# The second output half as seven quarter-size products instead of full row tiles, in a one-core float32 encoder layer

## The chip, the cores and the metric

The kernel runs on one core of a Trainium2 chip. The metric is the device time of one execution in microseconds (us): the median of 3 runs of the kernel before is 2171.01 us (2168.22 to 2172.7). Engines are named as in the profile: PE is TensorE (PEld its weight loads), DVE is VectorE, ACT is ScalarE, POOL is GpSimd, SP is SyncE, which here only starts DMA transfers.

## The reference, cut to what matters

The layer normalizes 1152 rows of 2048 numbers (1024 prompt rows and 8 streams of 16 rows), projects them, mixes them by sparse attention (first 1024 columns) and by a gated short convolution (last 1024 columns), and sends both through one output projection. The end of it is what the change touches:

```python
def _merge(x, attn, ga, conv, gb, w_out, g_post):
    z = jnp.concatenate([attn * jax.nn.silu(ga), conv * jax.nn.silu(gb)], axis=-1)
    return x + _rmsnorm(jnp.einsum('bte,ed->btd', z, w_out), g_post)
```

`z` is 1152 x 2048, `w_out` 2048 x 2048, all in float32. The norm needs the sum of squares of a whole row of 2048 results before any of them can be finished.

## The kernel before, in words

**Three passes for one product.** Each float32 operand is split into a high part (`hi`, a copy to the type float32r, by ACT) and a low part (`lo`, the remainder, a subtraction). A product is hi·hi + hi·lo + lo·hi, so every tile costs three matmuls. For a weight operand of 128 x 1024 numbers, ACT makes `w_hi` (`split_high`) and, in everything after the first half of the input projection, POOL makes `w_lo` (`split_low`, L1224). There are three places for such pairs (`RING`), and five places `w_raw` for raw weights, which SP fills by DMA (`load_weights`).

**Stages.** Group A (512 prompt rows and the 128 stream rows) goes through the input projection by a 2x2 scheme of seven products (`PAIR_OPS`; the low parts are made by DVE there). Group B (512 prompt rows) follows, 46 tiles by plain products, with the attention steps strewn between (`placement`, `SIDE`). Then the output: half A is four row tiles of 128 rows, half B five (the stream rows and the last four tiles). Each half goes over the 2048 output columns in four passes of 512 (`PAIRS`), and in a pass over the 2048 inner numbers by 8 weight operands. Work is laid out by slots: 8 slots to a tile, 4 slots to a weight operand. In `out_gemm` (L1349 ff.) one weight operand is followed by 24 matmuls of 512 columns in half A, by 30 in half B. Each result of 128 x 512 is multiplied by `g_post` on DVE (`product_out`, L2169, reads PSUM), squared and summed on ACT (L1702). Half A goes to a scratch tensor `z_og`; its rows are finished (`FIN`, L2337: times the inverse root plus the residual) during half B. Half B is finished at the very end.

**Order of the work around the change.** Every engine runs its own list in order and waits by semaphores. During the last pass of half A the rows of `z` for half B come in by DMA in pieces of 128 x 512 (L894), ACT copies their high part and DVE subtracts the low part (`z_high`, `z_low`, tiles `act_parts`), two pieces to each weight operand. ACT may split weight operand o only when PE is through with operand o-3; POOL follows ACT; PE follows POOL.

**The end of group A's input projection.** The raw rows for group B are scaled on DVE (`xb_scale`, L2011), copied on ACT and subtracted on DVE (`xb_low`, L1888). The eight sums that put the last seven products together (`combine`, L2031) stand among them. PE's first product of group B (`gemm`, L1339) waits for all of these sums, and for the low part of inner piece k only when it comes to k.

Of the kernel before, what the change touches and what calls it, by code (L numbers as in the profile page):

```python
# [95 lines left out]
OPS = OPS_A + 2 * (NT - NP)  # L96
# [125 lines left out]
def z_loads(slot):
# [6 lines left out]
    c, late = divmod(slot + 7 - Z_B, 4)  # L229
    return [(1, 2 * c), (1, 2 * c + 1)] if 0 <= c < KT // 2 and not late else []  # L230


def ended(slot):
# [4 lines left out]
    return [(n, i) for i in SHARE[TILES[n][0]][s - 4]]  # L238
# [51 lines left out]
def round_steps(b):  # L290
# [10 lines left out]
SPILLED_BY = {"IK": ("kiwi", 0), "QI": ("qi", 7), "QS": ("qi", 7), "KK": ("k", 1), "VV": ("v", 1), "QQS": ("ga", 7),  # L301
              "FIN": ("o", KT - 1)}
# [199 lines left out]
def timetable():  # L502
    side = placement()
    late = SLOTS * (OUT_B + 1)
    for i, step in enumerate([("RMS", "A")] + [("FIN", i) for i in range(4)]):
        side.setdefault(late + 3 * (i > 0) + 16 * max(i - 1, 0), []).append(step)
    side[TAIL] = [("RMS", "B")] + [("FIN", i) for i in range(4, 9)]
    return side


SIDE = timetable()
# [14 lines left out]
LOADING = ("IK", "QI", "QS", "IKS", "KK", "VV", "QQ", "QQS", "KS", "SS", "FIN")  # L526


def released_by(step):
# [26 lines left out]
    if kind == "FIN":  # L556
        return same[max(n - 1, 0):n]
# [1977 lines left out]
```

## Time and profile before

| | |
|---|---|
| runs | 2168.22, 2171.01, 2172.7 us |
| the profiled execution | 2172.03 us |
| its span, first to last instruction | 2170.2 us |
| PE busy | 2108.8 us, 97% |
| POOL busy | 456.8 us, 21% |
| last matmul of the program | ends at about 2150.9 us |

The profiled execution lies 1.0 us above the median. Its own time is 1.8 us more than its span. Times in the rows are microseconds from the start of the span. A row of the timeline gives the start, the duration, the engine, the line, the operation with its output and inputs, shapes, and how many instructions are merged (x3); in brackets the idle time before it and what ended it. A row of the windows gives a stretch, its length, the busy time of PE, PEld, DVE, ACT and POOL with their instruction counts, the granted clock of PE (1.00 is 2.4 GHz, 0.50 is 1.2 GHz), the share of DMA time and the GB/s.

### The profile page before, as it was taken

Reading aid. Unit: us, or ns where it says so; the run is one execution under the profiler, and the core shown is the slowest. Engines: PE = TensorE matmul, PEld = TensorE weight load, DVE = VectorE, ACT = ScalarE, POOL = GpSimd, SP = SyncE. Lnnn points to the kernel's source line nnn. Section 1 sums busy time; section 2 is a strip of 40 time slices with the busy share of each in tenths; the row PEclk is TensorE's granted clock in tenths of the full one; section 3 lists DMA queues with packets and bytes.
Section 4 is the critical chain, followed back from the end, with each engine's and each line's share of the span. In section 5 each row is a group of like instructions: output and inputs, shape, how many; then the busy total and the mean of one; then the engine's idle time right before and its main releaser. Section 6 shows DMA issues by size and latency. Waiting matters only on the chain.

```text
span 2170.2 us, 29575 instructions
## 1 busy us (share of the span) xinstructions
PE 2108.8 (97%) x11309; PEld 1850.4 (85%) x11309; DVE 1550.6 (71%) x2328; ACT 843.3 (39%) x1208; POOL 456.8 (21%) x201
## 2 busy tenths in 40 slices
PE   6999999999999989999999999999999999999996
PEld 5899999999999988788887777788788787888885
DVE  8877778888888877988586777899996544252003
ACT  8543333333333444334444244543324344332221
POOL 0000000000000023333333332234344222343331
PEclk9999999999999999999999999999999999999998
DMA  6443322223223446445355443322334432367233
GB/s 258 150 153 104 128 105 84 94 85 111 87 84 104 152 151 137 151 136 167 98 167 165 128 155 96 115 97 97 115 103 157 137 110 89 129 220 258 97 117 136
DMA packets 167676, 283.56 MB, mean 131 GB/s; under 512 B 43376, under 2 KB 97648, under 8 KB 166768
## 3 DMA queue, kind: packets, MB, share of 16 engines
q1 hardware_dynamic: 167536, 281.67, 39.7%
q8 instruction: 91, 1.49, 0.3%
q14 instruction: 49, 0.40, 0.1%
HBM read 240.05 MB, written 41.56 MB: 130 GB/s over the span
## 4 chain that ended last, share of the span: by engine, by line
PE 86%; DVE 9%; issue 1%; ACT 1%; DMA 1%; SPq 0%; DVEq 0%; ACTq 0%
PE ps L1272 33%; PE ps L1339 25%; PE ps L1372 18%; PE ps L1393 5%; PE ps L1442 2%; DVE isc L2206 2%; DVE top L2205 2%; PE ps L1245 2%; PE ps L1509 1%; DVE w_lo L1888 1%; DVE o_nat L2337 1%; DVE isc L2193 0%; DVE act_parts L1888 0%; ACT w_hi L1541 0%; PE ps L1489 0%
## 5 line engine op out<-in xcount | busy, mean ns | idle before, releaser
L1224 POOL TENSOR_TENSOR w_lo<-w_raw,w_hi 128x1024 fp32r<-128x1024 f32 x186 | 454.2, 2442 | 1674.6 <-ACT w_hi L1541 1674.6
L1272 PE MATMUL ps<-xop,w_hi 128*128 128x320 f32 x3424 | 757.7, 310 | 26.2 <-DVE w_lo L1888 17.5
L1339 PE MATMUL ps<-act_parts,w_hi 128*128 128x512 f32 x1952 | 619.0, 398 | 5.5 <-issue 5.5
L1272 PEld LDWEIGHTS ps<-xop,w_hi 128*128 128x128 f32 x3424 | 574.9, 189 | 28.5 <-DVE w_lo L1888 23.0
L1541 ACT ACTIVATE w_hi<-w_raw 128x1024 fp32r<-128x1024 f32 x338 | 357.7, 1059 | 604.0 <-PE ps L1372 195.9
L1272 PE MATMUL ps<-xop,w_lo 128*128 128x320 f32 x1712 | 530.3, 310 | 0.0
L1339 PEld LDWEIGHTS ps<-act_parts,w_hi 128*128 128x128 f32 x1952 | 362.1, 188 | 89.7 <-issue 8.5
L1339 PE MATMUL ps<-act_parts,w_lo 128*128 128x512 f32 x976 | 386.7, 396 | 0.0
L1372 PE MATMUL ps<-w_hi,act_parts 128*128 128x512 f32 x1024 | 338.1, 398 | 1.8 <-ACT nat L1702 1.8
L1272 PEld LDWEIGHTS ps<-xop,w_lo 128*128 128x128 f32 x1712 | 323.2, 189 | 0.0
L1372 PEld LDWEIGHTS ps<-w_hi,act_parts 128*128 128x128 f32 x1024 | 193.4, 189 | 48.6 <-ACT nat L1702 2.2
L1339 PEld LDWEIGHTS ps<-act_parts,w_lo 128*128 128x128 f32 x976 | 183.7, 188 | 44.1
L1372 PE MATMUL ps<-w_lo,act_parts 128*128 128x512 f32 x512 | 203.5, 398 | 0.0
L1888 DVE TENSOR_TENSOR w_lo<-w_raw,w_hi 128x1024 fp32r<-128x1024 f32 x152 | 185.5, 1221 | 17.8 <-ACT w_hi L1541 16.4
L2205 DVE MAX8 top<-isc 128x8 f32<-128x384 f32 (+6 forms) x209 | 183.0, 876 | 5.8 <-DVE nat L2145 0.8
L2206 DVE MATCH_REPLACE8 isc<-top,isc 128x384 f32<-128x384 f32 (+6 forms) x209 | 180.0, 861 | 0.0
L2031 DVE TENSOR_TENSOR ev<-ev,ps 128x320 f32<-128x320 f32 x240 | 108.1, 484 | 71.5 <-PE ps L1272 54.3
L2169 DVE TENSOR_TENSOR o_nat<-ps,gbc 128x512 f32<-128x512 f32 x20 | 13.8, 692 | 146.9 <-PE ps L1372 146.9
L1372 PEld LDWEIGHTS ps<-w_lo,act_parts 128*128 128x128 f32 x512 | 96.7, 189 | 22.9
L2193 DVE SCALAR_TENSOR_TENSOR isc<-ps,wi_nat,isc 128x384 f32<-128x384 f32 (+5 forms) x90 | 85.6, 951 | 36.3 <-ACT ps L1724 29.2
L1888 DVE TENSOR_TENSOR pt_lo<-ps,pt_hi 128x512 fp32r<-128x512 f32 x72 | 49.8, 691 | 83.0 <-ACT pt_hi L1541 81.8
L1541 ACT ACTIVATE w_hi<-w_sum 128x1024 fp32r<-128x1024 f32 x61 | 64.5, 1057 | 111.5 <-PE ps L1272 101.7
(196 smaller groups left out, 2031.9 us busy)
## 6 DMA issues: line engine op xcount, KB each, us to landing
w_raw<-in_w_in SPq DMA_DIRECT2D x244, 512.0 KB, 4.6
w_raw<-in_w_out SPq DMA_DIRECT2D x64, 512.0 KB, 5.1
conv<-in_x_prompt SPq DMA_DIRECT2D x16, 512.0 KB, 5.5
conv<-z_mix SPq DMA_DIRECT2D x28, 256.0 KB, 3.8
qraw<-z_qi SPq DMA_DIRECT2D x24, 256.0 KB, 4.4
x<-in_x_a SPq DMA_DIRECT2D x8, 640.0 KB, 9.5
out<-o_nat SPq DMA_DIRECT2D x10, 512.0 KB, 3.2
qraw<-z_q SPq DMA_DIRECT2D x16, 256.0 KB, 3.0
```

What stands on the lines that cost most here:

```text
L1224: nc.gpsimd.tensor_tensor(w_lo[:, r], weight_source(h), w_hi[:, r].bitcast(F32), ALU.subtract).then_inc(sem_w_lo, 1)
L1245: return nc.tensor.transpose(out, in_, ident[0:in_.shape[0], 0:in_.shape[0]])
L1272: last = nc.tensor.matmul(ps[:, bank, 0:HALF_A], wt[:, o % RING, k], xop[:, u, part, k], start=(start and k == 0 and wt is w_hi and part = ...
L1339: last = nc.tensor.matmul(ps[:, bank, 0:T_B], wt[:, r, k % 8], a[:, k], start=(k == 0 and wt is w_hi and a is act_hi), stop=(k == KT - 1 a ...
L1372: last = nc.tensor.matmul(out_place(pair, i), a, out_weights(wt, h)[:, k], start=(kk == 0 and part == 0), stop=(kk == KT - 1 and part == 2))
L1393: last = nc.tensor.matmul(ps[:, bank + x, 0:c], lhs, rhs[:, c * x:c * (x + 1)], start=(i == 0), stop=(i == len(operands) - 1))
L1541: return nc.scalar.activation(out, in_, ACT.Copy)
L1888: return nc.vector.tensor_tensor(out, x, hi.bitcast(F32), ALU.subtract)
L2031: nc.vector.tensor_tensor(out, out, ps[:, BANK[p, i], 0:HALF_A], op).then_inc(sem_cmb, 1)
L2193: ins = nc.vector.scalar_tensor_tensor(out=like(isc), in0=v, scalar=wi, in1=like(isc), op0=ALU.mult, op1=ALU.add)
L2205: link(nc.vector.max(top8[:], isc[:, 0:w]))
L2206: link(nc.vector.match_replace(isc[:, 0:w], top8[:], isc[:, 0:w], NEG_TAKEN))
```

## The change

Half A and everything before it stay, but for one reordering on DVE. Of half B's five row tiles, four (rows 512 to 1023 of `z`'s columns in scratch) are computed as a 2x2 block scheme: rows in two blocks of 256, inner numbers in two halves of 1024, output columns of a pass in two halves of 256. Seven products of blocks take the place of eight. Each is 2 row tiles x 8 inner pieces x 3 parts = 48 matmuls of 256 columns. The fifth row tile ("t") stays plain, 48 matmuls of 512 columns a pass.

- A pass has four sets (q = 0 to 3), each with four weight operands ("kinds"). Kinds 0 and 1 are raw weights; they serve t and the products p1, and p2 and p3's raw part. Kinds 2 and 3 hold sums of weights, made by DVE (`out_weight_sums`: four sums of 128 x 512 a set). For kind 3 the sum is written where `w_lo` will stand.
- In the fourth pass the raw kinds of all sets come first, then kind 2 of all sets, then kind 3.
- The row blocks need sums as well: `quarter_sums` (4 on DVE), `quarter_high` (8 copies on ACT), `quarter_low` (8 subtractions on DVE) for each of four quarters. Three quarters are made during the last pass of half A, the fourth at the start of half B. Their data come in five large DMAs, issued at one point (`load_quarters`).
- Products are put together by 7 additions a pass on DVE, which read PSUM (`add`), and the gain is multiplied on afterwards, in SBUF (`pair_gain`).
- Half A's rows are finished in 16 pieces of 512 columns with their DMAs on ACT's queue; half B's in 20 pieces, tile 4 first, then tiles 0 and 1, then 2 and 3.
- At the end of group A's input projection, three `xb_scale` move behind two `combine`, and six `xb_low` behind the last `combine`.

```diff
+OUT_OPS = ([(c, q, kind) for c in range(LAST_C) for q in range(QUARTERS) for kind in range(4)]
+           + [(LAST_C, q, kind) for q in range(QUARTERS) for kind in range(2)]
+           + [(LAST_C, q, kind) for kind in (2, 3) for q in range(QUARTERS)])
+PRODUCTS = {0: (("p1", "a11", 0),), 1: (("p2", "a12", 0), ("p3", "s4", 1)), 2: (("p5", "s1", 0), ("p6", "s2", 1)),
+            3: (("p7", "s3", 0), ("p4", "a22", 1))}
+def sum_step(g):
+    c, q = divmod(g, QUARTERS)
+    return (4 * g - 2, 4 * g + 1) if c < LAST_C else (16 * LAST_C + 5 + q,) * 2
+def fin_step(m):
+    return 6 + 2 * m
...
+            def load_quarters():
+                sp.wait_ge(sem_z_out, 16 * UNITS)
...
+                for name, h, c in (("a22", 1, 768), ("s3", 0, 768), ("a11", 0, 512), ("a12", 1, 512)):
+                    sp.dma_start(x_fixed_raw[:, X_PLACE[name], 1],
+                                 z_mix[D // 2 * h:D // 2 * (h + 1), c:c + 2 * P].rearrange("(k p) t -> p k t", p=P)
                                  ).then_inc(sem_z5_ld, 16)
+                sp.dma_start(z5_raw.rearrange("p h k t -> p (h k) t"),
+                             z_mix[:, T_ALL - P:T_ALL].rearrange("(k p) t -> p k t", p=P)).then_inc(sem_z5_ld, 16)
...
+            def out_rows(o):
+                c, q, kind = OUT_OPS[o - OPS_O]
+                pe.wait_ge(sem_w_lo, o + 1)
...
+                for name, x, half in PRODUCTS[kind]:
...
+                    for r in range(2):
+                        place = ps[:, OUT_BANK[name], HALF_O * r:HALF_O * (r + 1)]
+                        for k in range(2):
+                            for part, (u, wt) in enumerate(((0, w_hi), (0, w_lo), (1, w_hi))):
+                                x_part, w_part = x_row(x, q, u)[:, k, P * r:P * (r + 1)], out_halves(wt, o)[:, k, half]
+                                last = nc.tensor.matmul(place, x_part, w_part,
...
+            def quarter_high(q):
+                act.wait_ge(sem_x_sum, X_SUMS + 4 * (q + 1))
+                for name in ("a11", "a12", "a22", "s1", "s2", "s3", "s4"):
+                    copy(x_row(name, q, 0), x_row_raw(name, q)).then_inc(sem_z_hi, 1)
...
+            def quarter_sums(q):
+                dve.wait_ge(sem_z5_ld, 80)
+                dve.wait_ge(sem_gemm, operand(OUT_B - 4, 0) + 2 * q + 2)
...
+            def out_weight_sums(g, kind):
...
+                if kind == 2:
+                    nc.vector.tensor_tensor(t1, b12, b11, ALU.subtract).then_inc(sem_wsum, 1)
+                    dve.wait_ge(sem_wsum, SUMS_A + 4 * g + 1)
+                    nc.vector.tensor_tensor(t2, b22, t1, ALU.subtract).then_inc(sem_wsum, 1)
+                else:
+                    nc.vector.tensor_tensor(t3, b22, b12, ALU.subtract).then_inc(sem_wsum, 1)
+                    dve.wait_ge(sem_wsum, SUMS_A + 4 * g + 2)
+                    nc.vector.tensor_tensor(t4, t2, b21, ALU.subtract).then_inc(sem_wsum, 1)
...
-                    if p == NPAIR - 1 and i in (3, 4):
-                        for k in range(3 * i + 1, 3 * i + 4):
+                    if p == NPAIR - 1 and i in (3, 5):
+                        for k in {3: range(10, 13), 5: range(13, KT)}[i]:
                             xb_scale(k)
...
             combine(NPAIR - 1, 7)
+            for k in range(10, KT):
+                xb_low(k)
...
-            for step in SIDE[TAIL]:
-                final_step(step)
+            for t in range(len(OUT_OPS) + 1):
+                out_step(t)
```

How the instructions move is shown at three places.

First, DVE at the end of group A's input projection. `ev<-ev,ps` are the sums `combine`, `conv<-conv,g_t,gbc` is `xb_scale`, `act_parts` is `xb_low`. Before:

```order
L1888 TENSOR_TENSOR w_lo<-w_raw,w_hi 128x1024 [waits w_hi]
L2031 TENSOR_TENSOR ev<-ev,ps 128x320 [waits evc,gemm] x3
L2011 SCALAR_TENSOR_TENSOR conv<-conv,g_t,gbc 128x512 [waits a_ld3]
L2011 SCALAR_TENSOR_TENSOR conv<-conv,g_t,gbc 128x512 [waits a_ld4]
L2011 SCALAR_TENSOR_TENSOR conv<-conv,g_t,gbc 128x512 [waits a_ld5]
L1888 TENSOR_TENSOR act_parts<-conv,act_parts 128x512 [waits xb_hi] x6
L2031 TENSOR_TENSOR ev<-ev,ps 128x320 [waits cmb,gemm] x4
L2039 TENSOR_TENSOR ev<-ev,rs_a 128x640 [waits cmb]
```

After:

```order
L2144 TENSOR_TENSOR w_lo<-w_raw,w_hi 128x1024 [waits w_hi]
L2287 TENSOR_TENSOR ev<-ev,ps 128x320 [waits evc,gemm] x3
L2287 TENSOR_TENSOR ev<-ev,ps 128x320 [waits cmb,gemm] x2
L2267 SCALAR_TENSOR_TENSOR conv<-conv,g_t,gbc 128x512 [waits a_ld3]
L2267 SCALAR_TENSOR_TENSOR conv<-conv,g_t,gbc 128x512 [waits a_ld4]
L2267 SCALAR_TENSOR_TENSOR conv<-conv,g_t,gbc 128x512 [waits a_ld5]
L2287 TENSOR_TENSOR ev<-ev,ps 128x320 [waits cmb,gemm] x2
L2144 TENSOR_TENSOR act_parts<-conv,act_parts 128x512 [waits xb_hi] x6
L2295 TENSOR_TENSOR ev<-ev,rs_a 128x640 [waits cmb]
```

The sums for which PE waits no longer stand behind the six subtractions.

Second, ACT in the last pass of half A. Before, a copy of a weight operand alternates with two copies of rows:

```order
L1541 ACTIVATE w_hi<-w_raw 128x1024 [waits gemm,w_ld2]
L1541 ACTIVATE act_parts<-conv 128x512 [waits a_ld2,gemm]
L1541 ACTIVATE act_parts<-conv 128x512 [waits a_ld3,gemm]
L1541 ACTIVATE w_hi<-w_raw 128x1024 [waits gemm,w_ld3]
L1541 ACTIVATE act_parts<-conv 128x512 [waits a_ld0,gemm]
L1541 ACTIVATE act_parts<-conv 128x512 [waits a_ld1,gemm]
```

After, eight copies in a run stand between two weight operands, the first of them waiting for DVE's sums (`x_sum`):

```order
L1710 ACTIVATE w_hi<-w_raw 128x1024 [waits gemm,w_ld2]
L1710 ACTIVATE x_fixed<-x_fixed_raw 128x512 [waits x_sum]
L1710 ACTIVATE x_fixed<-x_fixed_raw 128x512 x2
L1710 ACTIVATE act_parts<-act_raw 128x512 x2
L1710 ACTIVATE x_fixed<-x_fixed_raw 128x512
L1710 ACTIVATE act_parts<-act_raw 128x512
L1710 ACTIVATE act_parts<-o_first 128x512 [waits z5_ld]
L1710 ACTIVATE w_hi<-w_raw 128x1024 [waits gemm,w_ld3]
L1710 ACTIVATE w_hi<-w_raw 128x1024 [waits gemm,w_ld4]
```

The next weight operand is behind the sums and the whole run of copies.

Third, DVE in half B. Before, between two passes it only finished rows of half A and multiplied five results from PSUM:

```order
L2169 TENSOR_TENSOR o_nat<-ps,gbc 128x512 [waits o_pe] x3
L2169 TENSOR_TENSOR o_nat<-ps,gbc 128x512 [waits gemm]
L2337 SCALAR_TENSOR_TENSOR fin_o<-fin_o,stat,fin_x 128x1024 [waits fx_ld0]
L2337 SCALAR_TENSOR_TENSOR fin_o<-fin_o,stat,fin_x 128x1024 [waits fx_ld1]
L2337 SCALAR_TENSOR_TENSOR fin_o<-fin_o,stat,fin_x 128x1024 [waits fx_ld0]
L2337 SCALAR_TENSOR_TENSOR fin_o<-fin_o,stat,fin_x 128x1024 [waits fx_ld1]
L2169 TENSOR_TENSOR o_nat<-ps,gbc 128x512 [waits o_pe] x4
```

After, in the second pass (`w_sum` and `w_lo_raw` are the sums of weights for kinds 2 and 3, `conv` and `ev` with `stat` the finishing of half A's rows):

```order
L2390 TENSOR_TENSOR w_sum<-w_raw 128x2x256 [waits w_ld4,w_ld3,w_lo]
L2392 TENSOR_TENSOR w_sum<-w_raw,w_sum 128x2x256 [waits wsum]
L2455 SCALAR_TENSOR_TENSOR conv<-conv,stat 128x512 [waits fx_ld0]
L2455 SCALAR_TENSOR_TENSOR ev<-ev,stat 128x512 [waits fx_ld1]
L2394 TENSOR_TENSOR w_lo_raw<-w_raw 128x2x256 [waits gemm]
L2396 TENSOR_TENSOR w_lo_raw<-w_sum,w_raw 128x2x256 [waits wsum]
L2390 TENSOR_TENSOR w_sum<-w_raw 128x2x256 [waits w_ld1,w_ld0,w_lo]
L2392 TENSOR_TENSOR w_sum<-w_raw,w_sum 128x2x256 [waits wsum]
```

All of these read two tensors from SBUF, and ACT, POOL and PE follow the weight sums.

## Rows read from the trace of the kernel before

**Rows 1.** The page: busy time of each engine; the chain that ended last, by engine.

```profile
PE 2108.8 (97%) x11309; PEld 1850.4 (85%) x11309; DVE 1550.6 (71%) x2328; ACT 843.3 (39%) x1208; POOL 456.8 (21%) x201
...
PE 86%; DVE 9%; issue 1%; ACT 1%; DMA 1%; SPq 0%; DVEq 0%; ACTq 0%
```

**Rows 2.** Timeline of PE, matmuls of 256 columns among those of 512.

```profile
963.58 0.28 PE L1393 MATMUL ps<-keys_hi,q_hi 128*128 128x256 f32 x1
...
964.29 0.62 PE L1339 MATMUL ps<-act_parts,w_hi 128*128 128x512 f32 x2
```

**Rows 3.** Timeline of PE in half A's last pass, 512 columns.

```profile
1900.05 0.39 PE L1372 MATMUL ps<-w_lo,act_parts 128*128 128x512 f32 x1
...
1919.03 0.39 PE L1372 MATMUL ps<-w_lo,act_parts 128*128 128x512 f32 x1
```

**Rows 4.** Windows: us, busy (count) of PE, PEld, DVE, ACT, POOL; PEclk, DMA share, GB/s.

```profile
2155.00:2166.00 11.00, 0.00 (x0) 0.00 (x0) 11.00 (x10) 0.00 (x0) 0.00 (x0) 0.50 0.90 358
...
793.00:796.00 3.00, 0.00 (x0) 0.00 (x0) 3.00 (x7) 0.71 (x1) 3.00 (x1) 0.50 0.41 65
796.00:799.00 3.00, 2.95 (x7) 2.40 (x8) 2.97 (x3) 0.74 (x1) 3.00 (x2) 0.50 0.00 0
...
1902.00:1907.00 5.00, 5.00 (x23) 4.04 (x22) 2.44 (x3) 2.10 (x3) 2.25 (x1) 1.00 1.04 346
```

**Rows 5.** Timeline of DVE at the end of group A's input projection.

```profile
786.16 1.28 DVE L2031 TENSOR_TENSOR ev<-ev,ps 128x320 f32<-128x320 f32 x3
787.36 3.79 DVE L2011 SCALAR_TENSOR_TENSOR conv<-conv,g_t,gbc 128x512 f32<-128x512 f32 x3
791.07 3.69 DVE L1888 TENSOR_TENSOR act_parts<-conv,act_parts 128x512 fp32r<-128x512 f32 x6
794.68 1.67 DVE L2031 TENSOR_TENSOR ev<-ev,ps 128x320 f32<-128x320 f32 x4
796.38 4.18 DVE L2039 TENSOR_TENSOR ev<-ev,rs_a 128x640 f32<-128x640 f32 x2
```

**Rows 6.** Timeline of POOL, there.

```profile
786.88 2.40 POOL L1224 TENSOR_TENSOR w_lo<-w_raw,w_hi 128x1024 fp32r<-128x1024 f32 x1 [782.20 <-ACT w_hi L1541]
792.83 7.05 POOL L1224 TENSOR_TENSOR w_lo<-w_raw,w_hi 128x1024 fp32r<-128x1024 f32 x2 [3.56 <-ACT w_hi L1541]
```

**Rows 7.** Timeline of PE, there.

```profile
790.24 0.31 PE L1272 MATMUL ps<-xop,w_lo 128*128 128x320 f32 x1
796.05 1.19 PE L1339 MATMUL ps<-act_parts,w_hi 128*128 128x512 f32 x2 [5.50 <-issue]
```

**Rows 8.** Timeline of POOL in half A's last pass.

```profile
1887.85 2.40 POOL L1224 TENSOR_TENSOR w_lo<-w_raw,w_hi 128x1024 fp32r<-128x1024 f32 x1 [3.20 <-ACT w_hi L1541]
```

**Rows 9.** Timeline of DVE, there and after.

```profile
1888.33 3.08 DVE L1888 TENSOR_TENSOR act_parts<-conv,act_parts 128x512 fp32r<-128x512 f32 x2 [6.60 <-ACT act_parts L1541]
...
1931.17 1.28 DVE L2169 TENSOR_TENSOR conv<-ps,gbc 128x512 f32<-128x512 f32 x2
```

**Rows 10.** Instructions of line L1224: count, duration in ns min/median/max.

```profile
L1224 POOL TENSOR_TENSOR w_lo<-w_raw,w_hi x186: 2367/2404/4141, 786.9 to 2131.0; 128x1024 fp32r<-128x1024 f32 x186
```

**Rows 11.** The same of line L1888 on DVE.

```profile
L1888 DVE TENSOR_TENSOR pt_lo<-ps,pt_hi x72: 680/692/694, 974.7 to 1855.0; 128x512 fp32r<-128x512 f32 x72
```

**Rows 12.** The same of line L1541 on ACT.

```profile
L1541 ACT ACTIVATE w_hi<-w_raw x338: 1039/1061/1084, 11.5 to 2129.9; 128x1024 fp32r<-128x1024 f32 x169
...
L1541 ACT ACTIVATE act_parts<-conv x40: 613/618/638, 771.5 to 1934.6; 128x512 fp32r<-128x512 f32 x40
```

**Rows 13.** DMA of line L896: issue in ns, and us to landing.

```profile
DMA to landing us min/median/max: 7.8/7.8/7.8
```

**Rows 14.** The chain that ended last, from the last matmul.

```profile
2150.91 0.02 issue
...
2154.14 1.28 DVE o_nat L2337
...
2156.62 9.57 DVE o_nat L2337 x8
```

More of the change, by code:

```diff
@@ L217, in z_pieces @@
         return [(0, 2 * s), (0, 2 * s + 1)]
-    c, late = divmod(slot - Z_B, 4)
-    return [(1, 2 * c), (1, 2 * c + 1)] if 0 <= c < KT // 2 and not late else []
+    return []
 def z_loads(slot):
@@ L228, in z_loads @@
         return [(0, k) for k in range(ZA, KT) if s == (k - ZA) // 2 + 1]
-    c, late = divmod(slot + 7 - Z_B, 4)
-    return [(1, 2 * c), (1, 2 * c + 1)] if 0 <= c < KT // 2 and not late else []
+    return []
 def ended(slot):
@@ L499, in placement @@
     return placed
[L502 to L511, printed above, removed]
+SIDE = placement()
 ORDER = [s for slot in sorted(SIDE) for s in SIDE[slot]]
@@ new lines, in build, with x_rows @@
+        fin_o = [conv[:, 4 * OW:5 * OW], ev_flat[:, 0:OW]]
+        fin_x = [conv[:, 5 * OW:6 * OW], ev_flat[:, OW:2 * OW]]
+        def x_rows(m):
+            spare = []
+            for k in (10, 11, 14, 15, 7):
+                row = x_moved_raw[:, k]
+                spare += [row[:, 0:OW], row[:, OW:2 * OW]]
+            spare += [last_rows[2][:, OW:2 * OW]]
+            sums = w_sum[:].rearrange("p k e -> p (k e)")
+            spare += [sums[:, 0:OW], sums[:, OW:2 * OW]]
+            spare += [x_fixed_raw[:, 2, u, 2 * q:2 * q + 2].rearrange("p k t -> p (k t)")
+                      for q in range(QUARTERS) for u in range(2)]
+            return spare[m]
@@ L1159, in _ @@
                 spill(n)
[L1161 removed]
+            for slot in range(SLOTS * NP, TAIL + 2):
                 n, s = divmod(slot, SLOTS)
@@ new lines, in out_gemm @@
+                use = bank_use(pair, i)
+                if c == 0:
+                    if use < 4:
+                        pe.wait_ge(sem_evac[use // 2], sum(1 for x in range(NP, OUT_A) if x % 2 == use // 2))
+                    else:
+                        pe.wait_ge(sem_nat_sq, use - 3)
+                for k in range(2):
+                    kk, z = 2 * c + k, slice(P * i, P * (i + 1))
+                    if pair == 0 and i == 0:
+                        pe.wait_ge(sem_z_lo, kk + 1)
+                    for part, (a, wt) in enumerate(((act_hi, w_hi), (act_hi, w_lo), (act_lo, w_hi))):
+                        last = nc.tensor.matmul(out_place(pair, i), a[:, kk, z], out_weights(wt, h)[:, k],
+                                                start=(kk == 0 and part == 0), stop=(kk == KT - 1 and part == 2))
@@ L1535, in _ @@
                     softmax_step(step)
+            for o in range(OPS_O, OPS):
+                out_rows(o)
         @block.scalar
@@ new lines, in pair_gain, with rows_root @@
+            def pair_gain(c, half):
+                for r in range(2):
+                    i = 2 * half + r
+                    dve.wait_ge(sem_nat_sq, 4 * PAIRS + 5 * c + 2 + i)
+                    nc.vector.tensor_tensor(o_piece(i, c), o_piece(i, c), gbc[:, OW * c:OW * (c + 1)], ALU.mult
+                                            ).then_inc(sem_o_cp, 1)
+            def rows_root(n, cut, squares):
+                some = [x[:, cut] for x in o_stat]
+                dve.wait_ge(sem_nat_sq, squares)
+                link(nc.vector.tensor_reduce(some[0], o_ssq[:, cut, :], AX_X, ALU.add))
+                nc.vector.tensor_scalar(some[1], some[0], 1.0 / D, EPS, ALU.mult, ALU.add).then_inc(sem_o_ms, 1)
```

595 lines of the change are left out of this document (411 added, 184 removed).

## Prediction

> **What bounds the kernel now.** I read the page first. PE is busy 2108.8 of 2170.2 us and carries 86% of the chain that ended last, DVE 9% [rows 1]. So time is to be won only where PE has less to do, where it waits, or after its last matmul. POOL's 21% looks harmless, but it is a mean over stages; POOL works only from 787 us on. Next the pace of matmuls. In the last pass of half A two `w_lo` matmuls start at 1900.05 and 1919.03, 27 groups of three apart: 18.98 / 81 = 0.2343 us for 512 columns [rows 3]. Six matmuls of 256 columns take 963.58 to 964.29, 0.71 / 6 = 0.1183 us each [rows 2]. Half B before is 4 passes x 8 operands x 30 = 960 matmuls, 225.0 us at 0.2344; with the end at 2150.91 [rows 14] it began at 1925.9. What follows the last matmul is 19.3 us.
>
> The timelines show a thing the page hides. POOL's subtraction of a weight operand runs 1887.85 to 1890.25 [rows 8]. DVE's two subtractions of 128 x 512, reading two SBUF tensors, begin at 1888.33 and take 3.08 us [rows 9], though a row of six takes 3.69, 0.6 each [rows 5]. 1890.25 + 1.2 = 1891.4 = 1888.33 + 3.08: DVE stood still until POOL was through. The same pair stands seven times in that pass. Subtractions that read PSUM and SBUF never do it: 72 of them lie between 680 and 694 ns [rows 11]. The other way round, POOL's 2404 ns become 4141 [rows 10]: the first of the two at 792.83 (7.05 us together [rows 6]) meets the run of six on DVE, 791.07 to 794.76 [rows 5], and 794.7 + 2.4 is where it ends. So POOL and DVE with two SBUF inputs take turns. Half B before has 32 POOL operands (77 us) in 225 us; nobody is hurt.
>
> **The change, part by part.**
>
> *Streaming.* Removed: 768 matmuls of 512 columns, 768 x 0.2344 = 180.0 us. Added: 4 x 7 x 48 = 1344 of 256, x 0.1183 = 159.0. The fifth tile's 192 stay. Half B on PE alone: 204.0 us, **-21.0**. Bounds: by columns alone 7/8 of 180.0, -22.5; with 0.1195 (the rows are rounded to 0.01), -19.4.
>
> A rule stands against the rows here. The Trainium skill ("TensorE: Matmul & The Clock Gate", Back-to-back issue gap) gives a gap of N/2.4 ns plus about 2.5 ns, so 215.8 and 109.2 ns, and the term would be -19.0. Both measured gaps are longer; I keep the rows.
>
> *The reordering near 790 us.* PE's last product of group A ends at about 790.5, the next matmul starts at 796.05 [rows 7], 0.3 us before the end of the fourth `combine` run (794.68 + 1.67) [rows 5]. Now nothing but three `xb_scale` stands before the last two. The scales wait for POOL until 789.28 [rows 6] and still end at 791.1, then two sums of 0.4: PE goes on at 792.0, **4.05** earlier. PE was at 1.2 GHz in the windows 793 to 799 [rows 4], after 2 us of rest; it resumes sooner now, which may give back 1.75 more (half of 796.05 to 799.6). Against it: the six `xb_low` and two products on SBUF run on DVE from 791.9, and the second weight operand's low part waits for POOL behind them, until 798.0 to 799.6, where PE wants it at 792.0 + 5.6 = 797.6: 0.4 to 2.0 lost. I take **-4.2**; bounds 0 (another wait later takes it) and -5.8.
>
> *The way into half B.* Call the last eight operands of half A A0 to A7, 24 x 0.2344 = 5.63 us each, from 1880.9. ACT may copy A5 once A2 is through (1897.8) and PE wants A5 at 1909.0. Before, two copies of 0.6 stood between. Now `quarter_high(0)` stands ahead of A5, and it waits for all five big DMAs. These bring 5.2 MB in short rows; the stretch at full DMA share moved 346 GB/s [rows 4], 15 us, and the one such DMA of before (1 MB) took 7.8 to land [rows 13]. Issued at about 1880.9, they are complete at 1899. Then 4 sums (2.6), 8 copies at 0.57 (two in a row take 1.14), A5's copy 1.06 [rows 12], the turn with DVE (about 1.5), POOL 2.4: A5 is ready at 1910.5, **1.5 late**. The second and third quarters go on like this, each 2.6 + 4.6 on ACT and 8 x 0.6 on DVE, with POOL's turns between. The third quarter's copies end at 1929, so operand 1 of half B is ready at 1933 and not at 1930.3: **2.7**. Operand 2 is behind the two weight sums, the last two results of half A (0.7 each), and their squares on ACT: **3.3**. Operand 3's sums stand behind `quarter_sums(3)`: **2.1**. Operand 4 is behind the eight copies of the fourth quarter: 4.6 + 1.1 + 2.4 against one operand of 2.8 on PE and the little lead: **3.0**. Sum **+12.6**. From below +3 (the DMAs land by 1895 and DVE gets its turns at once), from above +18 (they land at 1903).
>
> On the turn with DVE a page and the rows differ. The Trainium skill ("SBUF — State Buffer", Who interferes with whom) says that whoever issues first holds the shared pair for the whole instruction. The run of six was not interrupted after one instruction but held POOL for all of the rest. By the page, A5 would be 1.2 us earlier and this term about 11.
>
> *Half B from operand 4 on.* ACT, then POOL, then PE; PE alone needs 204.0 - 12.7 = 191.3. What POOL and DVE have to share: 55 POOL operands up to number 59, 132.0 us; on DVE 60 weight sums, 20 finishings of 512 columns (16 of half A's rows, 4 of tile 4), 12 gains and the rest of the last quarter (3), 95 x 0.6 = 57.0; small ones 2. That is 191.0, and then five operands of 2.81 on PE, 14.1: 205.1. PE has no lead at operand 4, so **+13.8**. The 7 additions a pass read PSUM and cost nothing here. The bound from below is +3: if DVE's weight sums with 2x256 inputs slip in beside POOL, only the chain to kind 3 remains (the set's first operand on PE 2.8, two sums 1.3, ACT 1.1, POOL 2.4: 7.6 us, where PE comes to it after 9.8). From above +28: each turn costs 0.1 more (150 turns), or a finishing row whose DMA lands late holds the weight sums behind it.
>
> *After the last matmul.* Before: gain 0.7, square 0.8, 5 statistics, ten finishings of 1.2; and the stretch 2155 to 2166 moved 358 GB/s [rows 4], so the stores set the end as much as DVE's 9.57 us [rows 14]. Now tiles 0, 1 and 4 are done ahead. DVE ends tiles 0 and 1 about 2.6 after PE (from operand 59 on: additions 2.9, squares 1.6, gain 1.4, turn 1.4, roots 1.4, eight finishings 5). Then 3 additions 2.1, squares 1.6, statistics and gains 1.9, roots 1.0, eight finishings; their 2 MB take 5.9 us at 358 GB/s and about 2 to land: 17.1, **-2.2**. Bounds -6 and +2.
>
> *Sum:* -21.0 - 4.2 + 12.6 + 13.8 - 2.2 = **-1.0**. The profiled execution took 2172.03, 1.0 above the median of 2171.01; so 2171.0 for a profiled execution like it and **2170** for the median.
>
> **Rivals.** What a measurement of this kernel can tell from no change is 0.2%, 4.3 us; so faster is below 2166.7, slower above 2175.3.
>
> Forecast, 0.35: the gain of PE is eaten by the entry and by the turns; 2164 to 2176. For it: the seven pairs of 3.08 us. Inside it 0.08 faster, 0.24 same, 0.03 slower.
>
> *PE stays the bound*, 0.31. DVE's sums run beside POOL or find gaps, and the quarters land early: -21.0 - 4.2 + 3 + 3 - 2.2 = -21.4, 2150. With the entry at 9 and the turns at 5 it is 2158. For it: PE waits for nothing today and each operand has two in store. Against it: rows 9. All faster.
>
> *DVE becomes the bound through its order*, 0.29; the other side. DVE stands in one list: finishing rows wait for their DMAs, gains for ACT's squares, and the weight sums stand behind them; each that reads two SBUF tensors lets POOL go first. It decides from the point where port work and gaps exceed 3.2 us an operand. Price: term four at +25, entry at +15: 2184. Against it: the loads are issued two operands ahead. All slower.
>
> *The reordering gives nothing*, 0.05: a wait further on takes the 4.2 back: 2174, half same, half slower.
>
> Together: faster 0.39, same 0.27, slower 0.34. The range 2152 to 2188 leaves the low end of the second and the high end of the third out.
>
> **What would show it.** The 256-column matmuls 0.118 apart within an operand: the first term. First matmul of group B at 792 and no 0.50 in the windows around it: the second. POOL's operand A5 after 1907, PE idle before operands 1 to 4 for 2 to 3 us each: the entry. In the passes PE waiting for `w_lo` by some 4 us a pass, POOL and two-SBUF DVE filling the time together (near 100%), DVE's sums lasting 1 to 3 us: the fourth. Last matmul near 2152 in a span of 2169. I am wrong if DVE's weight sums keep 0.6 to 0.7 us beside a busy POOL, or if the entry's DMAs land before 1895.

## The result, and the profile after

The changed kernel takes **2183.84 us** (median of 4 runs, 2180.62 to 2186.66) against 2171.85 for the kernel before (4 runs). The ratio is 1.0055, with a 95% interval of 1.0038 to 1.0073: slower by 12 us. The prediction was 2170, no change. The profiled execution has a span of 2181.3 us against 2170.2, so 11.1 us are to be explained.

PE waits in half B now, where it waited for nothing before. PE's waits from 1900 us on (what waited, for whom, us in total, times, longest):

```profile
engine line waited for: us in total, times, longest us
PE ps L1539 <- POOL w_lo L1352: 20.5, 10, 6.0
PE ps L1528 <- POOL w_lo L1352: 4.5, 5, 2.1
PE ps L1495 <- POOL w_lo L1355: 3.5, 1, 3.5
```

These 28.5 us are not yet the loss: after some of them PE ran part of an operand at 1.2 GHz (behind the 3.5 us before A5 the granted clock was 0.53 in 1909 to 1912). So I count by starts. Operand A5 would have begun at 1905.58 and began at 1909.28; operand 4 began at 1948.75; the last matmul of all ended at 2166.13. PE's own pace from A5 to operand 4 is 16.9 + 12.75 us (three operands of half A, one set), from operand 4 on 191.3. What is more is loss: **13.5 us** up to operand 4, **26.1** from there on. The pace itself is as forecast: twelve matmuls of 256 columns of one operand, the first at 2071.61 and the last at 2072.91, are 1.30 / 11 = 0.118 us apart [rows 2].

The windows around 790 us, where [rows 4] had no matmul in 793 to 796 and a clock of 0.50 (columns as there):

```profile
790.00:793.00 3.00, 1.90 (x12) 1.53 (x11) 3.00 (x7) 2.55 (x4) 0.00 (x0) 1.00 1.10 284
793.00:796.00 3.00, 3.00 (x15) 2.40 (x14) 3.00 (x6) 1.24 (x2) 2.63 (x1) 1.00 0.51 81
796.00:799.00 3.00, 2.01 (x9) 1.30 (x7) 1.74 (x5) 2.15 (x3) 3.00 (x1) 1.00 0.19 73
799.00:802.00 3.00, 2.17 (x9) 1.80 (x10) 0.00 (x0) 1.74 (x3) 3.00 (x2) 1.00 1.01 348
```

PE restarts in time and at full clock (granted clock 1.00), then waits 1.8 us near 799 for POOL. In the last pass of half A everything is 3.4 us earlier than before (A0 starts at 1877.5 instead of 1880.9).

The end of the program, DVE's timeline:

```profile
2141.88 0.17 DVE L2148 RECIPROCAL stat<-stat 128x1 f32<-128x1 f32 x1 [0.27 <-ACT stat L1870]
2142.07 1.65 DVE L2149 TENSOR_TENSOR stat<-stat 128x1 f32<-128x1 f32 x1
2143.76 2.32 DVE L2150 TENSOR_TENSOR stat<-stat 128x1 f32<-128x1 f32 x1
2146.12 0.15 DVE L2151 TENSOR_SCALAR stat<-stat 128x1 f32<-128x1 f32 x1
2146.31 2.13 DVE L2152 TENSOR_TENSOR stat<-stat 128x1 f32<-128x1 f32 x1
2148.48 2.86 DVE L2464 SCALAR_TENSOR_TENSOR o_first<-o_first,stat,act_raw 128x512 f32<-128x512 f32 x1
...
2153.24 2.84 DVE L2402 TENSOR_TENSOR act_raw<-act_raw,ps 128x512 f32<-128x512 f32 x4
```

and POOL's and PE's beside it:

```profile
2141.32 9.46 POOL L1352 TENSOR_TENSOR w_lo<-x_fixed_raw,w_hi 128x1024 fp32r<-128x1024 f32 x4 [2.45 <-ACT w_hi L1710]
2158.47 2.76 POOL L1352 TENSOR_TENSOR w_lo<-x_fixed_raw,w_hi 128x1024 fp32r<-128x1024 f32 x1 [7.69 <-ACT w_hi L1710]
```

```profile
2155.01 0.28 PE L1539 MATMUL ps<-w_hi,x_fixed 128*128 128x256 f32 x1
2161.29 0.58 PE L1539 MATMUL ps<-w_hi,x_fixed 128*128 128x256 f32 x1 [6.00 <-POOL w_lo L1352]
```

See two things. Multiplications of a single column, 0.16 us by themselves, take up to 2.3: each lets one of POOL's subtractions go first; the one-input reciprocal between them does not. And PE stands 6.0 us before the very last operand, because ACT's copy of it stands behind squares, which wait for the additions at 2153.24, which stand behind tile 4's finishing.

### The profile page after: what moved, and what is told of

It is laid out like the page before. It is cut to its first block, busy times and chain, and to the rows that moved or that the text cites. A ratio compares the mean times of both kernels' runs of the same rounds, so it can differ in the third digit from the quotient of the medians.

```text
span 2181.3 us, 31047 instructions
## 1 busy us (share of the span) xinstructions
PE 2099.0 (96%) x11885; PEld 1871.7 (86%) x11885; DVE 1693.4 (78%) x2483; ACT 883.3 (40%) x1261; POOL 543.6 (25%) x233
## 4 chain that ended last, share of the span: by engine, by line
PE 75%; DVE 16%; DMA 3%; issue 3%; ACT 2%; POOL 1%; SPq 1%; ACTq 0%; DVEq 0%
PE ps L1403 31%; PE ps L1470 25%; PE ps L1495 6%; PE ps L1560 5%; PE ps L1539 3%; PE ps L1609 2%; PE ps L1376 2%; DVE isc L2616 2%; DVE top L2615 1%; DVE act_parts L2144 1%; PE ps L1676 1%; PE ps L1528 1%; DVE w_lo L2144 1%; DVE x_fixed L2144 1%; ACT w_hi L1710 1%
## 5 line engine op out<-in xcount | busy, mean ns | idle before, releaser
L1355 POOL TENSOR_TENSOR w_lo<-w_raw,w_hi 128x1024 fp32r<-128x1024 f32 x154 | 380.5, 2472 | 1532.7 <-ACT w_hi L1710 1532.7
L1495 PE MATMUL ps<-w_hi,act_parts 128*128 128x512 f32 x512 | 173.0, 402 | 5.3 <-POOL w_lo L1355 3.5
L1710 ACT ACTIVATE w_hi<-w_sum 128x1024 fp32r<-128x1024 f32 x73 | 77.2, 1057 | 131.4 <-PE ps L1403 101.6
L1495 PEld LDWEIGHTS ps<-w_hi,act_parts 128*128 128x128 f32 x512 | 97.6, 191 | 29.1 <-POOL w_lo L1355 4.0
L1539 PE MATMUL ps<-w_hi,x_fixed 128*128 128x256 f32 x512 | 103.5, 290 | 14.2 <-POOL w_lo L1352 14.2
L1980 ACT ACTIVATE ps<-ps 128x384 f32<-128x384 f32 (+5 forms) x96 | 67.5, 740 | 91.6 <-PE ps L1560 91.6
L1495 PE MATMUL ps<-w_lo,act_parts 128*128 128x512 f32 x256 | 102.4, 400 | 0.0
```

The costliest lines, as they stand in the source:

```text
L1355: nc.gpsimd.tensor_tensor(w_lo[:, r], weight_source(h), w_hi[:, r].bitcast(F32), ALU.subtract).then_inc(sem_w_lo, 1)
L1495: last = nc.tensor.matmul(out_place(pair, i), a[:, kk, z], out_weights(wt, h)[:, k], start=(kk == 0 and part == 0), stop=(kk == KT - 1 and ...
L1539: last = nc.tensor.matmul(place, x_part, w_part, start=(q == 0 and r == 0 and k == 0 and part == 0), stop=(q == QUARTERS - 1 and r == 1 an ...
L1710: return nc.scalar.activation(out, in_, ACT.Copy)
```

## The experiments

Each ratio is to the kernel before on the same chip; the changed kernel has 1.0055. In the expectations, excess means starts against PE's own pace. Operands are numbered from the start of half B (0 to 63).

**Undo all but the reordering** (front_only: the kernel before with the reordered `xb_scale` and `xb_low`).

> The kernel before with the reordering near 790 us alone (three xb_scale behind two combine, six xb_low behind the last combine). Theory: the whole 3.4 us by which the last pass of half A comes earlier in the changed kernel is due to this edit and nothing takes it back, since PE waits for nothing after it: PE's first matmul of group B near 792, all later rows 3.4 earlier, 2168.4 us against 2171.85. Rival: a part of the 3.4 comes from elsewhere or a wait in the attention part takes it: 2170 to 2172.

0.9993 [0.9985, 1.0002], median 2169.05 against 2170.81: 1.8 us, not 3.4; its profiled execution gained 6.6 over the one of before, and its 11 runs lie between 2165.35 and 2173.23. A miss; later runs point to a contest near 793 us, told below.

**The copy of the last operand ahead of the squares** (split_first).

```diff
-                    if t == product_step(c, 2) + (c < LAST_C):
+                    if t == product_step(c, 2) + 1:
                         pair_squares(c, 0)
```

> The changed kernel with one line moved on ACT: in the last pass the squares of tiles 0 and 1 stand one step later, behind the copy of weight operand 63. Theory: the copy of operand 63 was ready to run from about 2150 and stood only behind squares whose additions DVE reached at 2153; now POOL makes its low part by 2153, the wait of 6.0 us at 2161.29 goes with the slower clock behind it, PE ends near 2158.3. What is late next is DVE (eight finishings of tiles 0 and 1 end about 2165 instead of 2167, since the turn at 2159 goes too), so the span shrinks by 2 to 4 us only: 2180 to 2182. Rival: PE's end sets the end: 7.9 less, 2176.

1.0068 [1.0054, 1.0081]. The wait went and PE's last matmul ended at 2158.0, 8.1 us sooner; the span stayed at 2181.4. So the 6.0 us were on nobody's path. Not even the expected 2 to 4 us came: the turn at 2159 went (2.10 us in the changed kernel, 0.16 here), but a finishing at 2151 now waited for POOL instead (2.88 in place of 0.74). DVE's list runs without a break, but for waits of 0.3 and twice 1.4 us for ACT's answers, from 2126.95 in the changed kernel and 2126.86 here to its end near 2178.6: DVE is the bound of the last 54 us. What starts this stretch is a load. The sums of the last pass read raw weights that are loaded once more, and DVE's timeline in the changed kernel shows it waiting for them twice:

```profile
2117.92 2.34 DVE L2390 TENSOR_TENSOR x_fixed_raw<-act_raw 128x512 f32<-128x512 f32 x1 [3.55 <-DMA act_raw<-in_w_out]
2126.95 0.69 DVE L2390 TENSOR_TENSOR x_fixed_raw<-act_raw 128x512 f32<-128x512 f32 x1 [4.76 <-DMA act_raw<-in_w_out]
```

SP may issue the second of these loads only when DVE's sums of the set before are through (2122.20), and issues it at 2122.27. No run takes these waits away, so what they cost at the end stays open.

**The low parts of half B's operands 8 to 63 on DVE** (low_dve).

```diff
-            for o in range(OPS_A, OPS):
+            for o in range(OPS_A, OPS_O + ON_POOL):
                 split_low(o)
...
+            def split_low(h):
+                dve.wait_ge(sem_w_hi, h + 1)
+                dve.wait_ge(sem_w_lo, h)
+                nc.vector.tensor_tensor(out_halves(w_lo, h), out_source(h), out_halves(w_hi, h).bitcast(F32), ALU.subtract
```

> The changed kernel with the low parts of half B's weight operands 8 to 63 made by DVE (same subtraction, 128x1024) in place of POOL; POOL is idle there. Theory (turns between POOL and DVE cost the passes 13 to 17 us): each low part takes 1.2 us, DVE's operations with two SBUF inputs last 0.6 to 0.7 each without exception, PE's waits for w_lo between operand 8 and 62 (12 us with the clock's part) fall under 2, and the span shrinks by 10 to 13: 2171 to 2174. The wait at operand 63 stays, 4 to 6. Rival (the waits come from the chain behind PE's operand g: two sums, copy, low part, and from DVE's waits for finishing rows' DMAs): DVE carries 66 us more in one list and the waits stay at 8 or more, 2180 to 2190.

1.0017 [1.0008, 1.0026]: 8 us less than the changed kernel though DVE does 56 operations more. Two details came out otherwise: the excess between operands 8 and 62 fell from 14.0 to 7.4 us and not under 2, and the wait before operand 63, expected to stay, fell from 6.0 to 0.3. The small operations are back at 0.16, in DVE's timeline of this kernel:

```profile
2134.49 0.15 DVE L2445 TENSOR_REDUCE stat<-o_ssq 128x1 f32<-128x4 f32 x1
...
2135.30 0.16 DVE L2151 TENSOR_TENSOR stat<-stat 128x1 f32<-128x1 f32 x1
2135.49 0.16 DVE L2152 TENSOR_TENSOR stat<-stat 128x1 f32<-128x1 f32 x1
...
2136.06 0.75 DVE L2466 SCALAR_TENSOR_TENSOR o_first<-o_first,stat,act_raw 128x512 f32<-128x512 f32 x1
```

**The quarters' data in 24 DMAs in the order of need** (quarters: `load_quarters` with a loop over q outside, a semaphore for each quarter).

> The changed kernel with the five large DMAs for half B's rows cut into 24 in the order of the quarters, each quarter with a semaphore of its own. Theory: operand A5's 3.54 us wait (5.2 with the slower clock behind it) comes from quarter 0 waiting for all 5.2 MB; now the first sums start near 1886 to 1890, the wait of A5 goes, and those of operands 1 to 3 of half B shrink by half: 2176 to 2179. Rival: SP's issuing (15.8 us for the five) grows with the number of DMAs or the copies and turns alone fill the entry: the wait moves to operand 0 to 4, 2182 to 2186.

1.0034 [1.0021, 1.0046]: 4.6 us less. A5 no longer waits; what is lost ahead of operands 1 to 3 did not shrink (7.3 us here, 5.9 in the changed kernel). The five DMAs were issued within 10 us (1877.5 to 1887.6), not 15.8 as the expectation says, which counts the store behind them. The first sums of the changed kernel had stood for the last of the five DMAs:

```profile
1897.00 0.69 DVE L2354 TENSOR_TENSOR act_raw<-x_fixed_raw 128x512 f32<-128x512 f32 x1 [18.64 <-DMA o_first<-z_mix]
```

**Turns or the length of the chain?** Two kernels were to tell. low_twice lengthens the chain to kind 3 on DVE; less_dve leaves POOL as it is and takes DVE's operations away.

> As low_dve, but for each operand of kind 3 DVE first makes the low part once more in two pieces of 128x512 that nobody reads (1.2 us added between the copy and the low part), so the chain to kind 3 is as long as it was with POOL (2.4) and DVE has 17 us more, but nobody takes turns. If the turns cost the time, PE's waits between operand 8 and 62 grow from the 5 us of low_dve to at most 9, 2174 to 2178 in all. If the length of the chain cost the time, they come back to the changed kernel's 13 or more, 2180 or above.

> The changed kernel with 40 of DVE's operations with two SBUF inputs left out of the passes: the two sums of kind 2 in the first three passes (24) and the 16 finishing rows of half A; a memset of one column that nobody reads stands in each one's place. (Left out: these sums and the finishing of half A's rows, so the results are not the layer's.) The chain to kind 3 (two sums, copy, POOL's low part) is as long as it was, and low parts stay on POOL. If what counts is the time that POOL and DVE have to share, PE's excess over its own pace between operands 8 and 62 (13.6 us in the changed kernel) falls to 5 to 8. If it is the length of POOL's subtraction in the chain behind PE, it stays at 11 to 14. The last stretch (DVE's list from 2128 on) is the same in both.

I count from the start of operand 8 to the end of operand 62 less PE's own 175.7 us (204.0 less eight operands of 25.5 and the last of 2.8):

| kernel | start of 8 | end of 62 | excess | time (one run where not a median), with before's median |
|---|---|---|---|---|
| changed | 1965.6 | 2155.3 | 14.0 | 2183.8, 2171.9 (medians) |
| low_dve | 1965.6 | 2148.7 | 7.4 | 2174.4, 2170.8 (medians) |
| low_twice | 1966.5 | 2159.3 | 17.1 | 2185.86, 2172.98 |
| less_dve | 1967.7 | 2148.1 | 4.7 | 2175.92, 2171.51 |

less_dve keeps POOL's 2.4 us in the chain to kind 3 and two thirds of the excess go: that length alone was not it. Nor were the loads of the finishing rows: DVE still waits for them in less_dve, 26.6 us in all from operand 8 on against 14.1 in the changed kernel. (Its 2175.92 holds 5.5 us of another origin, told under later quarters, so it is compared by its excess.) low_twice came out at its rival's number, which by itself would have said the opposite; but it put 17 us more (14 times 1.2) into DVE's one list. That the added work, and not the chain, made its 17.1 is my reading; no run separates the two there. My limit of 9 us for low_twice took turns for the whole price.

**The turns by themselves** (turns, turns2: small programs).

> A small program by itself (it writes constants to the outputs and computes nothing of the layer). POOL runs six subtractions of 128x1024 in a row while DVE runs eight operations of another kind in each phase. Theory (they take turns when both read two SBUF tensors): POOL alone 2.4 each; DVE alone 0.6 each; together, DVE's first waits until POOL's current one is through, up to 2.4, a run of eight without waits between then holds POOL for the rest of the run (POOL's one becomes 2.4 + 4.8), while eight that each wait for the one before give POOL a turn after each, 2.5 to 3.1 apiece; with one input in PSUM 0.7, with one input 0.6 or less, both never held; tiny ones with two SBUF inputs wait like large ones, 2 to 2.5 each. Rival (plain bandwidth sharing): each is stretched by a fixed share, tiny ones hardly at all.

DVE's phases of eight operations; the first is alone, the others run beside POOL's six subtractions (which end before the last two or three of DVE's):

```profile
23.60 4.91 DVE L78 TENSOR_TENSOR v<-v 128x512 f32<-128x512 f32 x8 [14.09 <-POOLq L49]
31.01 15.60 DVE L82 TENSOR_TENSOR v<-v 128x512 f32<-128x512 f32 x8 [2.51 <-POOL g L52]
49.21 15.97 DVE L86 TENSOR_TENSOR v<-v 128x512 f32<-128x512 f32 x8 [2.60 <-POOL g L52]
67.78 5.77 DVE L89 TENSOR_TENSOR v<-ps,v 128x512 f32<-128x512 f32 x8 [2.60 <-POOL g L52]
81.81 13.85 DVE L92 TENSOR_SCALAR v<-v 128x512 f32<-128x512 f32 x8 [8.26 <-POOL g L52]
98.26 12.05 DVE L95 TENSOR_TENSOR small<-small 128x1 f32<-128x1 f32 x8 [2.60 <-POOL g L52]
```

and POOL's six alone and beside the second of these phases:

```profile
9.64 13.82 POOL L52 TENSOR_TENSOR g<-g 128x1024 fp32r<-128x1024 f32 x6 [9.20 <-DVEq L71]
28.64 15.62 POOL L52 TENSOR_TENSOR g<-g 128x1024 fp32r<-128x1024 f32 x6 [5.18 <-DVEq L101]
```

They go one by one: DVE's first five start 2.74 apart, POOL's 2.75. A full POOL operation (2.30) is here the price of every DVE operation with two SBUF inputs, of one column as of 512; POOL pays only what DVE's lasts (0.45). With one input in PSUM nobody waits (0.72 apart). Two guesses fell: a run without waits is interrupted just the same, and one SBUF input of 512 columns takes turns too (2.48 apart). The Trainium skill ("SBUF — State Buffer", Who interferes with whom) has both the whole-instruction block and the reason for the last: `copy` and `tensor_scalar` can enter a two-port mode. The run agrees: both start 2.48 apart beside POOL.

> A small program by itself (constants to the outputs, nothing of the layer). POOL's two subtractions of 128x1024 become ready when DVE is two operations into a run. In turns, where POOL was there first, they took one each: POOL 2.75 apart. In the changed kernel POOL was held for a whole run of six. Theory A (a run of DVE without a wait lets nobody in): phase 1 (eight of 128x512, two SBUF inputs) POOL's first starts to work when all eight are through, 5.9 us instead of 2.3; phase 2 (the same with one wait for DVE's own result after the fifth) POOL gets in there, about 4.1; phase 3 (four of 128x1024) like phase 1; phase 4 (PSUM inputs) 2.3. Theory B (one each, always): POOL's first takes 2.3 to 2.9 in every phase.

POOL's two, ready inside a run of DVE, one row for each phase:

```profile
15.49 5.39 POOL L50 TENSOR_TENSOR g<-g 128x1024 fp32r<-128x1024 f32 x2 [15.04 <-DVE v L72]
24.84 5.38 POOL L50 TENSOR_TENSOR g<-g 128x1024 fp32r<-128x1024 f32 x2 [3.96 <-DVE v L78]
34.24 6.44 POOL L50 TENSOR_TENSOR g<-g 128x1024 fp32r<-128x1024 f32 x2 [4.02 <-DVE v L86]
43.37 4.77 POOL L50 TENSOR_TENSOR g<-g 128x1024 fp32r<-128x1024 f32 x2 [2.68 <-DVE v L92]
```

Theory B in these phases: one each (in the third, 6.44 us, DVE's operations are twice as long). Yet in the layer POOL was held for a whole run of DVE [rows 5, 6]. That both happen, later runs showed.

**Combinations.** combo8 is low_dve, quarters and split_first, with `final_rows(1)` behind the last three additions; combo2 has the low parts on DVE from operand 2 on.

> low_dve, quarters and split_first together, and the finishing of tile 1 moved behind the last three additions. From low_dve's 2174.4: quarters 6 less, the copy of operand 63 ahead of the squares lets DVE go on 2.0 sooner, the finishing rows fill the 1.4 in which DVE waits for the last squares: 2165. If the bound at the end is DVE's list, as its gapless run from 2128 on in split_first says, the last two are worth their 3.4; if it is the stores, nothing: 2168.

> As combo8, with the low parts on DVE from operand 2 of half B on instead of 8. Operands 2 to 7 cost DVE 7.3 us and POOL no turns (11 us of waits for w_lo at operands 1 to 7 in low_dve). Theory: the entry loses 3 to 5 us less: 2160 to 2163. Rival: DVE's own list (quarter sums, subtractions, weight sums) is full there and the low parts come as late as POOL's: 2165 to 2167.

0.9966 [0.9953, 0.9978] and 0.9963 [0.9949, 0.9977]: both faster than the kernel before. By its ratio combo8 is 11 us below low_dve, where the DMAs account for about 5. The other 6 fit a bound by DVE, since the last 1.4 us waits for squares shrank to 0.3 or less; but no run has the two moves at the end alone, so their share is worked out, not measured. Of the 3 to 5 us expected from combo2 over combo8 only 0.7 came by the ratios, less than their intervals.

**Later quarters** (spread, early).

> combo2 with the third and fourth quarter of half B's rows made later: PE needs quarter q only at operand 4q of half B, so quarter 2 is summed, copied and subtracted at steps 0 to 2 (where quarter 3 stood) and quarter 3 at steps 4 to 6, each behind the weights' sums and low part of its step. DVE ran without a gap from 1910 to 1944 in combo2 and PE's excess was 4.0 at operand 2 and 3.5 at operand 4. Theory (the entry is DVE's list, which was ahead of need): both waits go, a part comes back at operands 5 to 8 (2): 5 us less, 0.994 of the kernel before. Rival (the work only moves and DVE is as full further on): within 1.5 us of combo2.

> As spread, with the low parts of half A's last three operands and of operands 0 and 1 on DVE as well, so that POOL does nothing from there on. Each costs DVE 1.15 instead of up to 2.3 of POOL's time in which DVE waits (two waits of 2.2 at 1898 to 1904, one of 2.1 at 1912, one of 2.2 at 1920 in combo2). Expected against spread: 0 to 2 us less, since the quarters have slack there now.

0.9992 [0.9983, 1.0002] and 0.9987 [0.9978, 0.9996]: spread is a miss (0.994 was expected), and early, 1.1 us below it, stays within its 0 to 2 of it. The quarters' subtractions came in one piece each and the low parts of operands 5 and 9 stood behind them (PE waited 4.5 and 3.5). Another part came from elsewhere: the profiled span of spread is 12.3 us longer than that of combo2 (2170.4, 2158.1), and 5.5 of it were already there at 837 us, over instructions that combo2 has word for word. DVE's six `xb_low` in combo2 and in spread:

```profile
792.35 3.69 DVE L2152 TENSOR_TENSOR act_parts<-conv,act_parts 128x512 fp32r<-128x512 f32 x6
```

```profile
792.16 8.12 DVE L2152 TENSOR_TENSOR act_parts<-conv,act_parts 128x512 fp32r<-128x512 f32 x6
```

POOL beside them, again combo2 and spread, and what PE paid in spread:

```profile
793.32 8.78 POOL L1363 TENSOR_TENSOR w_lo<-w_raw,w_hi 128x1024 fp32r<-128x1024 f32 x2 [3.56 <-ACT w_hi L1718]
```

```profile
793.14 5.39 POOL L1363 TENSOR_TENSOR w_lo<-w_raw,w_hi 128x1024 fp32r<-128x1024 f32 x2 [3.56 <-ACT w_hi L1718]
```

```profile
813.33 0.66 PE L1568 MATMUL ps<-keys_hi,qv 128*128 128x384 f32 x1 [5.30 <-issue]
```

One pattern holds POOL until the run is over, the other alternates. Of the eleven profiled kernels (not twelve, as the expectation below has it) that have the reordering and POOL's claim there, eight show 3.69 (one of them 3.68) and three (spread, early, less_dve) 8.12. Each kernel has one profile, so these cannot tell whether the outcome belongs to the execution or to the kernel; for the execution speak the same instructions and the 12 runs of spread, 11.3 us from lowest to highest. It would explain medians between two levels.

**The contest near 793 taken away** (after2 and before2: the changed kernel, and the kernel before with the reordering, with DVE making that one low part; best2: combo2 with it; best_smooth: best2 with the fourth quarter in halves at steps 4 to 7).

```diff
+            dve.wait_ge(sem_w_hi, OPS_A + 2)
+            dve.wait_ge(sem_w_lo, OPS_A + 1)
+            r = (OPS_A + 1) % RING
+            low(w_lo[:, r], weight_source(OPS_A + 1), w_hi[:, r]).then_inc(sem_w_lo, 1)
```

> The changed kernel with the low part of group B's second weight operand made by DVE behind the six xb_low, in place of POOL. The profiles of twelve kernels with the same instructions there show two outcomes: the six xb_low take 3.69 us and POOL waits for them (PE then waits 1.8 near 799), or POOL and DVE alternate, the six take 8.1, what follows on DVE is 4.3 late, and PE stands 5.3 us near 808 to 813; the rows after 837 are 5.5 later. Theory (the spread of 6 us among runs of every kernel with the reordering is this race): without POOL's claim there is one outcome, PE goes on at 797.7 without a wait, runs lie within 3 us, and the median is 2 to 4 below the changed kernel's (about +12.5 against before): +8.5 to +10.5. Rival: the spread comes from elsewhere and stays at 6.

> The kernel before with the reordering and the same low part on DVE. Theory: the reordering is worth what the good outcome shows, 3.4, and the wait of 1.8 near 799 goes too: 4 to 5.5 us less than before in all runs, 0.9975 to 0.998, against 0.9993 with the reordering alone. Rival: as front_only, 0.999 and runs 8 us apart.

> combo2 with the low part of group B's second operand on DVE. combo2's five runs lay between 2159.9 and 2168.4. Theory: the higher ones are the alternating outcome; now all lie near 2158 to 2161, 0.994 of the kernel before. Rival: 0.996 with the old spread.

> As best2, with only the fourth quarter made later, in halves: sums at step 4, four copies each at steps 5 and 6, four subtractions each at steps 6 and 7 (needed at operand 12). In combo2 PE's excess was 3.5 at operand 4 behind the fourth quarter's eight subtractions; spread moved two quarters and paid 4.7 and 3.7 at later operands, where each came in one piece. Expected: the 3.5 goes, at most 1.5 comes back at operands 8 and 9: 2 us below best2. If DVE has no room there either: equal or up to 2 above.

after2: 1.0051 [1.0037, 1.0064], a miss: 11.1 us above the kernel before, where 8.5 to 10.5 were expected; its five runs within 1.9 us (the changed kernel's four within 6.0). before2: 0.9980 [0.9970, 0.9989], ten runs within 3.9. best2: 0.9951 [0.9939, 0.9964]. best_smooth: 0.9947 [0.9934, 0.9959], 2159.73 against 2171.28, **the lowest of all**. The spread shrank where the contest went, by less for best2 (5.2, and 8.5 for combo2); best2 lies between its theory and its rival, and its profiled execution, at 2163.65 its slowest, has the 3.69, so the contest is not the only source of spread. What the contest costs is not settled by the medians: after2 and best2 lie within the intervals of their counterparts with it, and before2's interval just overlaps that of front_only. In after2 the wait of 1.8 us near 799 went, but one of 1.3 stands at 810 that the changed kernel lacks, and the entry waits longer (4.09 at A5, 3.54 in the changed kernel). best2 and best_smooth differ by 0.9 us, less than their intervals; the wait at operand 4 did go (3.35 in best2, none after), and between operands 8 and 62 the excess rose from 9.0 to 12.1.

## Why the prediction was wrong

| term | predicted | measured |
|---|---|---|
| streaming | -21.0 | -21.0 (pace as forecast) |
| reordering | -4.2 | -3.4 in the profile, -1.8 by medians |
| way into half B | +12.6 | +13.5 |
| half B from operand 4 on | +13.8 | +26.1 |
| after the last matmul | -2.2 | -4.1 |
| sum | -1.0 | +11.1 |

*Streaming* was right: 0.118 us between matmuls of 256 columns, as in the rows, where the gap worked out from the Trainium skill ("TensorE: Matmul & The Clock Gate", Back-to-back issue gap) was 0.109.

*Reordering*: the restart and the clock came as told, the wait for POOL (1.8 us) near its upper value. What I had as one number has two outcomes. The row of before, 7.05 us for two subtractions [rows 6], was one of them, and I took it for a rule. Small programs and three later profiles show POOL and DVE alternating instead.

*The way in*: right in size, in part by luck: A5 with the slow clock behind it lost 5.3 us where I had 1.5, operands 1 to 4 together 8.3 where I had 11.1. Its first step, the five DMAs landing at 1897.0 (forecast 1899), was right in cause: quarters took A5's wait away.

*Half B from operand 4 on* is the step that failed. I added up what POOL and DVE must share, 191 us against PE's 191, and took PE's end as the thing to find. Of the 26.1, operands 4 to 7 have 4.1, operands 8 to 62 14.0, the last one 8.0. The first two, 18.1 against 13.8, are the term that I had forecast, under-sized; of the 14.0, taking POOL's part (low_dve) or 40 of DVE's operations (less_dve) away removes 7 and 9. The last 8.0 are another thing, and on nobody's path: from 2126.95 on, when PE starts operand 54, DVE's list sets the end (split_first). In that stretch eight DVE operations stood for POOL, 15.8 us together beyond what they take alone. Four of them are on one or two columns and took 8.2 us, where my sum had 2 for all small ones. My 95 operations times 0.6 priced the turns by duration; in DVE's own list the price goes by count. Finished tiles ahead of the next additions lengthen the list, and the second loads of weights, for which my sum had no term, let it start only at 2126.95.

*After the last matmul*: the 15.2 us that followed it are no term of their own; in split_first they are 23.4 with the same end. Counting from PE's last matmul was the wrong cut, and that this term came near its forecast (-4.1, -2.2) is luck.

So the rival "DVE becomes the bound through its order" is what came, at its price of 2184. Its mechanism was half right: the single list is the bound at the end (split_first), and its order fits combo8. DVE did wait for finishing rows' DMAs too (4.9 us at 1980.8 the longest), but less_dve waits for them longer and loses less, so they are not the main cause. It left out the sums and the finishing together, so their shares stay open. Also open: what decides between holding and alternating.

## What to carry to other kernels

An operation on DVE with two SBUF inputs beside a busy POOL can cost a whole POOL operation (2.3 us here), whatever its size: count such operations, and put the small ones where POOL rests or give POOL's work to DVE. Before working out a tail from the last matmul, follow the other engine's list back from the end and look for its last real wait; where that lies ahead of PE's end, PE's waits behind it are worth nothing, and what the list waited for there (here a load) is the next thing to ask about. Where two engines meet closely, one profile shows one outcome: runs that spread more than those of the kernel before (7.9 us in front_only, 4.8 before) can be the sign of a second.

## What the hardware showed that I had not expected

- A 128x1 multiplication took 2.3 us beside POOL and 0.16 alone (turns, and the changed kernel's end).
- Same instructions, same place: 3.69 us or 8.12 us for six subtractions, with 5.5 us of difference at 837 us.
- DVE's `tensor_scalar` on one SBUF input took turns with POOL (2.48 apart, 0.46 alone), while the same engine's reads of PSUM never did (0.72 apart, each waiting for the one before).
